# First norm's squares summed on GpSimd, its statistic's matmuls shrunk and moved, and the gates' projection moved ahead of y's transposes

## The chip, the cores and the metric

The kernel runs on the 8 cores of one Trainium2 chip, one sequence of the batch on each core, with no traffic between cores. The metric is the device time in microseconds of the slowest core; lower is better.

## The reference

Two layers; each has a token-mixing sub-layer and a gated feed-forward one. What the change touches is the first RMS norm of a layer and what follows it:

```python
def rms_norm(x, g):
    xf = x.astype(jnp.float32)
    y = xf * lax.rsqrt(jnp.mean(xf * xf, axis=-1, keepdims=True) + EPS)
    return (y * g.astype(jnp.float32)).astype(x.dtype)
...
    h = rms_norm(x, norm1_g) * (1 + scale1) + shift1
    proj = h @ w_in
    ...
    # pooling (A), chunkwise retention (B), gated linear attention (C) on the columns of proj
    gate_logits = (g_a @ gla_wa2 + gla_ba).astype(jnp.float32)      # g_a: 16 columns of proj
    ...
    mixed = jnp.concatenate([y_pool, y_ret, y_gla], axis=-1) @ w_out
    x = x + gate1 * mixed
    # second norm, W_up, causal conv of width 3, silu(gate) * value, W_down, residual
```

The width is 1024, the sequence 2048 tokens, the feed-forward width 2816.

## The kernel before

x lives in SBUF for the whole run, transposed: features on the 128 partitions in 8 slices (KC), tokens along the free axis, in 8 blocks ("duos") of 256 tokens. Weights of a layer come by DMA while the work before runs.

**The mixer.** `pe_iter`, `act_iter`, `dve_iter` and `pool_iter` are one iteration each of a software pipeline on TensorE, ScalarE, VectorE and GpSimd; t runs from -4 to 17 (for layer 1, t = -4 and -3 run inside the last product with W_down of layer 0). Iteration t does the attention of chunk t (128 tokens), the projections of chunk c = t+1, and, at a slower pace, the output projection of the duo two chunks back (`pe_wo`). The order on each engine is the order of the code; semaphores carry everything else.

Every second iteration (t even, up to 10) prepares a coming duo's first norm. ScalarE squares x into `sq` (line 1078, bf16, 128x2048). At the end of `pe_iter` TensorE multiplies the 8 slices of `sq` by a matrix of 1/1024, which sums over partitions and slices into `ps[4]` (line 838). At the start of iteration t+1 ScalarE takes Ln (line 1036) and, after the gates' softplus (lines 1042 and 1044), Exp (line 1052), which gives `rstd`. GpSimd multiplies x by it into `xn` (line 539), ahead of its update of the state, `R` (line 545) and the bf16 copy of it (line 547). VectorE scales and shifts `xn` into `hT` in iteration t+2 (line 1315).

Also every second iteration (t even, up to 12) TensorE projects the gates' 16 columns for a duo into `ps[5]` (line 831, near the end, ahead of line 838); ScalarE copies them to `gaT` (line 1103, its last act in the iteration), and `pe_iter` of t+1 multiplies them by `wa2b` (line 705) right after the scores.

**Order on TensorE in an iteration:** scores (line 697), gate logits (705), first half of the output projection (677), in layer 0 modulation products (634), state product (735), outputs (746 and 747), projection of rotary q and k (668) into `ps[5]`, cumulative sums (683, 685), further projections (668), second half of the output projection (677), pooling (792, 793), transposes of q and k (802, waits for v_qkg, line 1342), a projection (668), transposes of y (811), pooling's mix (815), a projection (668), and in even iterations lines 831 and 838.

**Order on VectorE:** mask (1307), residual (1299), in even iterations `hT` (1315), state sum `tmpR` (1324), rotary (1328 and 1329 out of PSUM, 1331 and 1332 from SBUF and SBUF to `qkt`), sum of squares of the heads (1335), y's normalisation (1338), gates on q and k (1342), y's product (1345), residual (1299), copies (1351, 1353, 1361).

**Order on GpSimd:** table `F` (534; printed of iteration t at its start), `xn` (539, odd iterations), `R` (545), `Rbf` (547), in layer 0 the issue of modulation weights' DMAs (469), `kpad` (559, waits for line 1342), and for t = -1, 0, 1 the scaling of rows of W_out (567). SyncE's loads of W_out's staging buffers and of x's duos 4 to 7 wait for those scalings (lines 426 and 427, then 395).

`ps01` is one PSUM tensor of two banks; scores fill it, then the outputs use columns 0 to 383 of each bank (`O01`).

Of the kernel before, what the change touches and what calls it, by code (L numbers as in the profile page):

```python
# [138 lines left out]
def build(nc):  # L139
# [190 lines left out]
    def sems(text):  # L330
        return [Tally(nc, n) for n in text.split()]
# [15 lines left out]

    g_h2, g_am, g_zero, g_F, g_n1, g_R, g_rbf, g_kp, g_wo, g_n2, g_act, g_last = sems("g_h2 g_am g_zero g_F g_n1 g_R g_rbf g_kp g_wo g_n2 g_act g_last")

# [20 lines left out]
    def in_c(t): return 0 <= t + 1 < 16  # L370
    def in_w(t): return 2 <= t < 18
    def st_duo(t): return t // 2 + 2 if t % 2 == 0 and 0 <= t // 2 + 2 < 8 else None
# [154 lines left out]
    def pool_iter(e, l, t):  # L527
# [3 lines left out]
        if 0 <= t + 2 < 16:  # L531
# [3 lines left out]
                                   fac.unsqueeze(1).unsqueeze(3).broadcast_to([128, 2, 8, 24]), ALU.mult))  # L535
        if st_duo(t - 1) is not None:
            du = 8 * l + st_duo(t - 1)
            e.wait_ge(a_rstd.sem, du + 1)
            g_n1.up(e.tensor_tensor(xn, X[:, du % 8], rstd.unsqueeze(1).broadcast_to([128, KC, 256]), ALU.mult))  # L539
        if 13 <= t < 16:  # L540
            pool_n2(e, l, t - 13)
        if in_t(t):
            e.wait_ge(v_tmp.sem, g + 1); e.wait_ge(a_eb.sem, g + 1)
            e.wait_ge(g_rbf.sem, g); e.wait_ge(g_zero.sem, l + 1)
            g_R.up(e.tensor_tensor(R, tmpR, G[:, t % 2].unsqueeze(2).broadcast_to([128, 4, 96]), ALU.mult))  # L545
            e.wait_ge(g_R.sem, g + 1); e.wait_ge(p_o.sem, g)
# [8 lines left out]
        if in_c(t):  # L555
            e.wait_ge(v_rot.sem, n + 1); e.wait_ge(v_qkg.sem, n + 1); e.wait_ge(p_ds.sem, nn(n))

            for a in range(2):
                ins = e.tensor_copy(kpad[:, 4 * a:4 * a + 4, :].rearrange("p (b h) d -> p b (h d)", h=2).rearrange("p b (x d) -> p b x d", d=64)[:, :, 0:4:3, 0:48],
                                    qkt[:, 8 * a + 4:8 * a + 8, 0:48].rearrange("p (b h) d -> p b h d", h=2))  # L560
            g_kp.up(ins)
        if -1 <= t <= 1:
            for i in ((0, 1), (2, 3), (4,))[t + 1]:
                k = WSC[i]
                sc = col(("pscale", l), k, 1) if k < 2 else col(("gng", l), k - 5, 1)
                e.wait_ge(d_wst[i % 2].sem, 16 * ((3, 2)[i % 2] * l + i // 2 + 1))
# [8 lines left out]
    def pool_ffn(e, l):  # L575
        e.wait_ge(p_wo.sem, 32 * (l + 1)); e.wait_ge(v_x.sem, 64 * (l + 1)); e.wait_ge(a_pm.sem, 16 * (l + 1)); e.wait_ge(g_rbf.sem, 16 * (l + 1))
        for hf in range(2):
# [22 lines left out]
            for m in range(8):  # L600
# [13 lines left out]
                if r == 1 and m == 0:  # L614
                    for i in range(43, 48):
                        pool_am(e, i)
                if r == 1 and m == 4:
                    pool_iter(e, 1, -4)
                    pool_iter(e, 1, -3)
            if r == 3:  # L620
# [67 lines left out]
    def pe_iter(e, l, t):  # L688
# [22 lines left out]
        if in_w(t):  # L711
# [4 lines left out]
            e.wait_ge(v_qkg.sem, 16 * l + min(t, 15) + 1)  # L716
            if st_duo(t - 1) is not None:
                e.wait_ge(a_ln.sem, 8 * l + st_duo(t - 1) + 1)
            e.wait_ge(a_pm.sem, 16 * l + min(t, 16))
# [10 lines left out]
        if in_t(t):  # L730
# [17 lines left out]
            p_o.up(ins)  # L748

        if in_c(t):  # L750
            if t == -1:
# [19 lines left out]
            e.wait_ge(v_qkg.sem, n); e.wait_ge(a_pm.sem, nn(g))  # L771
            if st_duo(t - 1) is not None:
                e.wait_ge(a_ln.sem, 8 * l + st_duo(t - 1) + 1)
            pe_proj(e, c, 1408, 1792, 4, p_qkg)
# [24 lines left out]
        if in_c(t):  # L799
# [21 lines left out]
        if in_c(t):  # L821
            pe_proj(e, c, 2192, 2576, 3, p_gg)

        if ga_duo(t) is not None:
            if t == -2:
                e.wait_ge(d_win.sem, 128 * (l + 1))
            e.wait_ge(v_h.sem, 8 * l + ga_duo(t) + 1)
            e.wait_ge(v_x.sem, n_x(l, t, 1))
            e.wait_ge(v_rb.sem, nn(n + 1 if in_c(t) else 0))
            for k in range(KC):  # L830
                ins = e.matmul(ps[5][:, 0:256], Win[:, k, 2176:2304], hT[:, ga_duo(t) % 2, k, :], start=(k == 0), stop=(k == KC - 1))  # L831
            p_ga.up(ins)

        if st_duo(t) is not None:
            e.wait_ge(a_sq.sem, 8 * l + st_duo(t) + 1)
            e.wait_ge(v_qkg.sem, nn(n + 1 if in_c(t) else 0)); e.wait_ge(a_pm.sem, nn(g + 1))
            for k in range(KC):
                ins = e.matmul(ps[4][:, 0:256], onesb, sq[:, k, :], start=(k == 0), stop=(k == KC - 1))  # L838
            p_st.up(ins)

# [38 lines left out]
    def pe_down(e, l, hf):  # L879
        r = 2 * l + hf  # L880
        for m in range(8):
# [15 lines left out]
            if hf == 0 and m < 4:  # L897
                if m == 0:
                    e.wait_ge(v_conv.sem, 44 * r + 44)
                pe_n2(e, l, 4 + m)  # L900
            if r == 1 and m == 3:
                e.wait_ge(v_conv.sem, 88)
                pe_iter(e, 1, -4)
                pe_iter(e, 1, -3)

# [123 lines left out]
    def act_iter(e, l, t):  # L1029
        g = 16 * l + t  # L1030
        c = t + 1
        n = 16 * l + c
        if st_duo(t - 1) is not None:
            du = 8 * l + st_duo(t - 1)
            e.wait_ge(p_st.sem, du + 1); e.wait_ge(a_rstd.sem, du)
            a_ln.up(e.activation(lnv, ps[4][:, 0:256], AF.Ln, bias=epsc, scale=1.0))
        if in_c(t):
# [11 lines left out]
        if st_duo(t - 1) is not None:  # L1049
            du = 8 * l + st_duo(t - 1)  # L1050
            e.wait_ge(a_ln.sem, du + 1); e.wait_ge(g_n1.sem, du)
            a_rstd.up(e.activation(rstd, lnv, AF.Exp, scale=-0.5))  # L1052
# [44 lines left out]
        if in_c(t):  # L1097
            e.wait_ge(p_gg.sem, n + 1)
            a_sgg.up(e.activation(sg[:, c % 2, 384:768], ps[3][:, 0:384], AF.Silu))
            e.activation(junk, onec, AF.Exp)  # L1100
        if ga_duo(t) is not None:
            e.wait_ge(p_ga.sem, 8 * l + ga_duo(t) + 1); e.wait_ge(p_gl.sem, nn(n + 1 if in_c(t) else 0))
            a_ga.up(e.copy(gaT[0:16, :], ps[5][0:16, 0:256]))

# [338 lines left out]
```

## Time and profile before

| | us |
|---|---|
| median of 3 runs | 1629.63 (1628.62 to 1630.8) |
| the profiled execution, slowest core | 1629.34 |
| its span (core 4) | 1628.1 |
| spans of the other cores | 1615.9 to 1628.0 |
| TensorE busy | 1507.0 (93%) |
| VectorE, ScalarE, GpSimd busy | 1038.4, 759.9, 726.4 |
| granted TensorE clock, mean of the cores | 0.992 to 0.996 |

TensorE is busy in 93% of the span, so only what shortens its stream or one of its gaps can shorten the run; the other engines matter through what they release for it.

### The profile page before, as it was taken

The numbers are of one execution on the slowest core, as the hardware profiler recorded it, in microseconds if no ns is written. First come the engines' busy times: TensorE is split into PE (matmuls) and PEld (weight loads), VectorE is DVE, ScalarE is ACT, GpSimd is POOL, SyncE is SP. The second block draws the span as 40 slices with busy tenths as digits, with TensorE's granted clock in tenths as the row PEclk, the third lists the DMA queues.
The fourth block names the chain that finished last, engine by engine and source line by source line (L and its number), as shares of the span: only waits on it lengthen the run. The fifth ranks groups of instructions, "written<-read, shape, count | busy, mean of one in ns | idle before, by whom it ended". The sixth has DMA issues, their size and how long they took to land.

```text
span 1628.0 us, 29196 instructions; the slowest of 8 cores (1615.9 to 1628.1 us)
## 1 busy us (share of the span) xinstructions
PE 1507.0 (93%) x10240; PEld 884.1 (54%) x10240; DVE 1038.4 (64%) x1452; ACT 759.9 (47%) x1201; POOL 726.4 (45%) x574
## 2 busy tenths in 40 slices
PE   1388999999999999999998999999999999999998
PEld 1266777775444444444445777777544444444457
DVE  6255666657777427999225666666777732888744
ACT  4244555564666414666205555656454430445422
POOL 2364433365777454776517423337344441344301
PEclk9999999999999999999999999999999999999999
DMA  9974320007767546665593000002444442644262
GB/s 277 182 180 109 54 46 15 2 1 153 155 153 155 103 113 122 151 142 130 95 151 85 2 2 2 2 2 40 88 77 74 74 86 41 112 77 79 43 165 115
DMA packets 40077, 148.59 MB, mean 91 GB/s; under 512 B 5248, under 2 KB 5632, under 8 KB 38016
## 3 DMA queue, kind: packets, MB, share of 16 engines
q0 software_dynamic: 26112, 90.27, 33.2%
q1 hardware_dynamic: 13392, 54.10, 10.4%
q10 hardware_dynamic: 432, 2.36, 0.4%
q8 instruction: 87, 1.43, 0.3%
q14 instruction: 54, 0.44, 0.1%
HBM read 228.57 MB, written 8.39 MB: 146 GB/s over the span
## 4 chain that ended last, share of the span: by engine, by line
PE 72%; DVE 11%; DMA 7%; issue 4%; ACT 3%; POOL 2%; DVEq 0%; ACTq 0%; SPq 0%; POOLq 0%
PE ps L875 28%; PE ps L668 15%; PE ps L895 11%; PE ps L677 6%; DVE arena L1397 4%; PE ps L955 3%; DMA arena<-ada_w 3%; DVE arena L1400 3%; DMA arena<-w_in 2%; DVE arena L1399 2%; DMA arena<-w_down 1%; PE ps L802 1%; PE ps L838 1%; PE ps L831 1%; DMA arena<-ada_t 1%
## 5 line engine op out<-in xcount | busy, mean ns | idle before, releaser
L875 PE MATMUL ps<-arena 128*128 128x512 bf16 x2784 | 605.3, 379 | 3.4 <-DVE arena L1400 3.0
L875 PEld LDWEIGHTS ps<-arena 128*128 128x128 bf16 x2784 | 271.2, 98 | 336.4 <-issue 15.3
L587 POOL TENSOR_TENSOR arena<-arena 128x1024 bf16<-128x1024 f32 x88 | 208.1, 2364 | 277.7 <-ACT arena L1157 277.7
L668 PE MATMUL ps<-arena 128*128 128x384 bf16 (+1 forms) x1792 | 301.0, 320 | 0.4 <-issue 0.3
L1397 DVE SCALAR_TENSOR_TENSOR arena<-ps,arena 128x1023 f32<-128x1023 f32 x176 | 225.0, 1278 | 93.7 <-ACT arena L1149 93.5
L1149 ACT ACTIVATE arena<-ps,arena 128x1024 f32<-128x1024 f32 x176 | 212.3, 1206 | 144.2 <-PE ps L875 144.1
L1400 DVE SCALAR_TENSOR_TENSOR arena<-ps,arena 128x1022 f32<-128x1022 f32 x176 | 224.9, 1278 | 9.4 <-issue 0.2
L668 PEld LDWEIGHTS ps<-arena 128*128 128x128 bf16 x1792 | 172.1, 100 | 88.2 <-issue 3.1
L895 PE MATMUL ps<-arena 128*128 128x512 bf16 x924 | 202.6, 381 | 3.6 <-DMA arena<-w_down 3.0
L1416 DVE SCALAR_TENSOR_TENSOR arena<-ps,arena 128x512 f32<-128x512 f32 (+2 forms) x80 | 50.7, 643 | 218.4 <-PE ps L895 156.6
L895 PEld LDWEIGHTS ps<-arena 128*128 128x128 bf16 x924 | 90.6, 98 | 112.4 <-issue 6.5
L677 PE MATMUL ps<-arena 128*128 128x256 bf16 x1024 | 121.5, 272 | 7.7 <-issue 4.5
L1157 ACT ACTIVATE arena<-arena 128x1024 f32<-128x1024 f32 x88 | 92.8, 1055 | 61.8 <-DVE arena L1400 61.8
L573 POOL TENSOR_TENSOR arena<-arena 128x1024 f32<-128x1024 f32 x48 | 112.7, 2355 | 13.0 <-DMA arena<-ada_t 10.3
L677 PEld LDWEIGHTS ps<-arena 128*128 128x128 bf16 x1024 | 98.9, 98 | 24.6 <-issue 10.5
L539 POOL TENSOR_TENSOR arena<-arena 128x2048 f32<-128x2048 f32 x16 | 72.5, 4530 | 81.5 <-ACT arena L1052 81.5
L519 POOL TENSOR_TENSOR arena<-arena 128x2048 f32<-128x2048 f32 x16 | 73.7, 4609 | 50.2 <-ACT arena L1027 35.2
L1299 DVE SCALAR_TENSOR_TENSOR arena<-ps,arena 128x256 f32<-128x256 f32 x128 | 55.5, 477 | 42.8 <-PE ps L677 42.6
L1307 DVE TENSOR_TENSOR arena<-ps,arena 128x1024 bf16<-128x1024 f32 x32 | 39.2, 1225 | 62.9 <-PE ps L697 62.9
L1399 DVE TENSOR_TENSOR arena<-arena 128x2 f32<-128x2 f32 x88 | 73.2, 832 | 9.2
L545 POOL TENSOR_TENSOR arena<-arena 128x384 f32<-128x384 f32 x32 | 27.2, 850 | 116.2 <-DVE arena L1324 116.2
L1148 ACT COPY arena<-ps 128x2 f32<-128x2 f32 x88 | 14.3, 162 | 133.6 <-PE ps L875 133.6
(174 smaller groups left out, 1848.4 us busy)
## 6 DMA issues: line engine op xcount, KB each, us to landing
arena<-w_up POOLq DMA_DIRECT2D x88, 512.0 KB, 5.4
arena<-ada_t SPq DMA_DIRECT2D x48, 512.0 KB, 4.4
arena<-w_down POOLq DMA_DIRECT2D x32, 704.0 KB, 8.5
arena<-w_in POOLq DMA_DIRECT2D x16, 644.0 KB, 18.8
arena<-ada_w SPq DMA_DIRECT2D x16, 512.0 KB, 14.4
arena<-ada_w POOLq DMA_DIRECT2D x32, 256.0 KB, 6.1
outT<-arena SPq DMA_DIRECT2D x7, 1024.0 KB, 3.9
arena<-xT SPq DMA_DIRECT2D x6, 1024.0 KB, 13.9
```

The lines of the kernel that those rows point to most:

```text
L519: g_n2.up(e.tensor_tensor(dst, X[:, du], rstd.unsqueeze(1).broadcast_to([128, KC, 256]), ALU.mult))
L573: g_am.up(e.tensor_tensor(adar[i % 3], adar[i % 3], crow, ALU.mult))
L587: g_act.up(e.tensor_tensor(actb[:, j, :], Y[:, j % 2, 0, :], Y[:, j % 2, 1, :], ALU.mult))
L668: ins = e.matmul(ps[bank][:, 0:c1 - c0], hT[:, c // 2 % 2, k, 128 * (c % 2):128 * (c % 2) + 128], Win[:, k, c0:c1], start=(k == 0), stop=( ...
L677: ins = e.matmul(ps[4 + b][:, 256 * i:256 * i + 256], Wout[:, k, (m0 + i) * 128:(m0 + i + 1) * 128], yT[:, (t - 2) // 2 % 2, k, :], start= ...
L875: ins = e.matmul(pair(u)[:, 512 * tb:512 * tb + 512], wu[:, J % 3, k, 128 * q:128 * q + 128], src[:, k, :], start=(k == 0), stop=(k == KC ...
L895: ins = e.matmul(ps[6 + tb], w[:, j, :], actb[:, j, 512 * tb:512 * tb + 512], start=(j == 0), stop=(j == NJ - 1))
L1149: a_y.up(e.activation(Y[:, j % 2, q, :], pair(u)[:, :], AF.Identity, bias=col(("cb", l), ch, 1), scale=col(("cw", l), 88 + ch, 1)))
L1157: a_silu.up(e.activation(Y[:, J % 2, 1, :], Y[:, J % 2, 1, :], AF.Silu))
L1397: chain(e, e.scalar_tensor_tensor(Yb[:, 1:1024], P[:, 0:1023], col(("cw", l), 44 + ch, 1), Yb[:, 1:1024], ALU.mult, ALU.add))
L1399: e.tensor_tensor(Yb[:, 0:2], Yb[:, 0:2], halc[:, :, ch], ALU.add)
L1400: v_conv.up(e.scalar_tensor_tensor(Yb[:, 2:1024], P[:, 0:1022], col(("cw", l), ch, 1), Yb[:, 2:1024], ALU.mult, ALU.add))
```

## The change

Three things. (1) After `kpad`, `pool_iter` of an even t calls the new `pool_sqs`: GpSimd adds the 8 slices of `sq` pairwise, in three adds (4 + 4 slices into `sqa`, in f32, 2 + 2, 1 + 1 into `sqs`, in bf16). The statistic's matmuls shrink from 8 of 256 columns to 2 of 128, into the free columns of `ps01` (`S01`), and move from the end of iteration t to iteration t+1, behind the outputs; so Ln moves behind the softplus, and `xn` behind `R` and `Rbf`. (2) The gates' projection moves ahead of y's transposes, and its evacuation ahead of pooling's. (3) For layer 1, t = -4 and -3 run after different pieces of the product with W_down. Waits on `a_ln` move to the scores of two iterations later.

```diff
+    sqa = arena[:, nb0 + 4096:nb0 + 8192].bitcast(F32).rearrange("p (k t) -> p k t", k=4)
+    sqs = arena[:, RLIM - 512:RLIM].bitcast(BF16)
...
+    S01 = ps01[:, :].rearrange("p (b c) -> p b c", b=2)[:, :, 384:512]
...
@@ pool_iter
-        if st_duo(t - 1) is not None:
-            du = 8 * l + st_duo(t - 1)
-            e.wait_ge(a_rstd.sem, du + 1)
-            g_n1.up(e.tensor_tensor(xn, X[:, du % 8], rstd.unsqueeze(1).broadcast_to([128, KC, 256]), ALU.mult))
         if 13 <= t < 16:
             pool_n2(e, l, t - 13)
...
             g_rbf.up(e.tensor_copy(Rbf[:, (t + 1) % 2], R))
+        if st_duo(t - 1) is not None:
+            du = 8 * l + st_duo(t - 1)
+            e.wait_ge(a_rstd.sem, du + 1); e.wait_ge(g_sqs.sem, du + 1)
+            g_n1.up(e.tensor_tensor(xn, X[:, du % 8], rstd.unsqueeze(1).broadcast_to([128, KC, 256]), ALU.mult))
...
             g_kp.up(ins)
+        if st_duo(t) is not None:
+            pool_sqs(e, 8 * l + st_duo(t))
         if -1 <= t <= 1:
...
+    def pool_sqs(e, du):
+
+        e.wait_ge(a_sq.sem, du + 1)
+        g_ps.up(e.tensor_tensor(sqa, sq[:, 0:4, :], sq[:, 4:8, :], ALU.add))
+        e.wait_ge(g_ps.sem, 2 * du + 1)
+        g_ps.up(e.tensor_tensor(sqa[:, 0:2, :], sqa[:, 0:2, :], sqa[:, 2:4, :], ALU.add))
+        e.wait_ge(g_ps.sem, 2 * du + 2); e.wait_ge(p_st.sem, du)
+        g_sqs.up(e.tensor_tensor(sqs, sqa[:, 0, :], sqa[:, 1, :], ALU.add))
...
-                if r == 1 and m == 4:
-                    pool_iter(e, 1, -4)
-                    pool_iter(e, 1, -3)
+                if r == 1 and m in (3, 4):
+                    pool_iter(e, 1, m - 7)
@@ pe_iter
+            if st_duo(t - 2) is not None:
+                e.wait_ge(a_ln.sem, 8 * l + st_duo(t - 2) + 1)
             for q in range(4):
                 ins = e.matmul(ps01[:, 256 * q:256 * q + 256], kT[:, q, :], qz[:, q, :, :], start=True, stop=True)
...
             p_o.up(ins)
 
+        if st_duo(t - 1) is not None:
+            e.wait_ge(g_sqs.sem, 8 * l + st_duo(t - 1) + 1)
+            for b in range(2):
+                ins = e.matmul(S01[:, b, :], onesb, sqs[:, 128 * b:128 * b + 128], start=True, stop=True)
+            p_st.up(ins)
+
         if in_c(t):
...
             pe_proj(e, c, 1024, 1408, 2, p_gr)
 
+        if ga_duo(t) is not None:
+            if t == -2:
+                e.wait_ge(d_win.sem, 128 * (l + 1))
+            e.wait_ge(v_h.sem, 8 * l + ga_duo(t) + 1)
+            e.wait_ge(v_x.sem, n_x(l, t, 1))
+            e.wait_ge(v_rb.sem, nn(n + 1 if in_c(t) else 0))
+            for k in range(KC):
+                ins = e.matmul(ps[5][:, 0:256], Win[:, k, 2176:2304], hT[:, ga_duo(t) % 2, k, :], start=(k == 0), stop=(k == KC - 1))
+            p_ga.up(ins)
+
         if in_t(t):
             e.wait_ge(v_y.sem, g + 1); e.wait_ge(a_pool.sem, g + 1)
...
             pe_proj(e, c, 2192, 2576, 3, p_gg)
-
-        if ga_duo(t) is not None:
...
-        if st_duo(t) is not None:
-            e.wait_ge(a_sq.sem, 8 * l + st_duo(t) + 1)
-            e.wait_ge(v_qkg.sem, nn(n + 1 if in_c(t) else 0)); e.wait_ge(a_pm.sem, nn(g + 1))
-            for k in range(KC):
-                ins = e.matmul(ps[4][:, 0:256], onesb, sq[:, k, :], start=(k == 0), stop=(k == KC - 1))
-            p_st.up(ins)
...
@@ pe_down
-            if r == 1 and m == 3:
+            if r == 1 and m in (3, 4):
                 e.wait_ge(v_conv.sem, 88)
-                pe_iter(e, 1, -4)
-                pe_iter(e, 1, -3)
+                pe_iter(e, 1, m - 7)
@@ act_iter
-        if st_duo(t - 1) is not None:
-            du = 8 * l + st_duo(t - 1)
-            e.wait_ge(p_st.sem, du + 1); e.wait_ge(a_rstd.sem, du)
-            a_ln.up(e.activation(lnv, ps[4][:, 0:256], AF.Ln, bias=epsc, scale=1.0))
         if in_c(t):
...
         if st_duo(t - 1) is not None:
             du = 8 * l + st_duo(t - 1)
+            e.wait_ge(p_st.sem, du + 1); e.wait_ge(a_rstd.sem, du)
+            a_ln.up(e.activation(lnv.rearrange("p (b t) -> p b t", b=2), S01, AF.Ln, bias=epsc, scale=1.0))
             e.wait_ge(a_ln.sem, du + 1); e.wait_ge(g_n1.sem, du)
             a_rstd.up(e.activation(rstd, lnv, AF.Exp, scale=-0.5))
...
+        if ga_duo(t) is not None:
+            e.wait_ge(p_ga.sem, 8 * l + ga_duo(t) + 1); e.wait_ge(p_gl.sem, nn(n + 1 if in_c(t) else 0))
+            a_ga.up(e.copy(gaT[0:16, :], ps[5][0:16, 0:256]))
         if in_t(t):
             e.wait_ge(p_pm.sem, g + 1)
```

## Rows read from the trace of the kernel before

**Rows 1.** The page: busy time by engine, and one of its costliest groups.

```profile
PE 1507.0 (93%) x10240; PEld 884.1 (54%) x10240; DVE 1038.4 (64%) x1452; ACT 759.9 (47%) x1201; POOL 726.4 (45%) x574
...
L573 POOL TENSOR_TENSOR arena<-arena 128x1024 f32<-128x1024 f32 x48 | 112.7, 2355 | 13.0 <-DMA arena<-ada_t 10.3
```

**Rows 2.** Timeline (start us, length us), TensorE, layer 1, t = 4 and 5.

```profile
939.51 0.60 PE L697 MATMUL ps<-arena 128*128 128x256 bf16 x4
...
940.03 1.91 PE L677 MATMUL ps<-arena 128*128 128x256 bf16 x16
...
956.11 1.04 PE L838 MATMUL ps<-arena 128*128 128x256 bf16 x8
956.99 0.60 PE L697 MATMUL ps<-arena 128*128 128x256 bf16 x4
958.01 0.24 PE L705 MATMUL ps<-arena 128*128 128x192 bf16 x1 [0.42 <-ACT arena L1103]
958.65 1.91 PE L677 MATMUL ps<-arena 128*128 128x256 bf16 x16 [0.40 <-issue]
...
961.41 1.46 PE L668 MATMUL ps<-arena 128*128 128x384 bf16 x8
...
970.37 0.61 PE L802 MATMUL ps<-arena 128*128 128x128 bf16 x8
...
973.86 0.60 PE L697 MATMUL ps<-arena 128*128 128x256 bf16 x4
```

**Rows 3.** Timeline, GpSimd, layer 1, t = 5 (line 539) and t = 6.

```profile
959.67 4.53 POOL L539 TENSOR_TENSOR arena<-arena 128x2048 f32<-128x2048 f32 x1 [6.43 <-ACT arena L1052]
...
980.65 0.83 POOL L545 TENSOR_TENSOR arena<-arena 128x384 f32<-128x384 f32 x1 [9.36 <-DVE arena L1324]
981.67 0.54 POOL L547 CAST arena<-arena 128x384 bf16<-128x384 f32 x1 [0.19 <-POOL arena L545]
985.81 1.17 POOL L559 COPY arena<-arena 128x192 bf16<-128x192 bf16 x2 [3.60 <-DVE arena L1342]
```

**Rows 4.** Timeline, VectorE, layer 1: one row each of t = 4, 5 and 6.

```profile
942.04 0.88 DVE L1299 SCALAR_TENSOR_TENSOR arena<-ps,arena 128x256 f32<-128x256 f32 x2 [0.60 <-PE ps L677]
...
964.39 0.82 DVE L1331 TENSOR_TENSOR arena<-arena 128x192 bf16<-128x192 f32 x1 [0.24 <-DVE arena L1329]
...
979.77 0.55 DVE L1324 TENSOR_TENSOR arena<-ps,arena 128x384 f32<-128x384 f32 x1
```

**Rows 5.** Timelines of GpSimd, VectorE and TensorE, layer 0, t = 1.

```profile
116.40 4.53 POOL L539 TENSOR_TENSOR arena<-arena 128x2048 f32<-128x2048 f32 x1 [0.26 <-ACT arena L1052]
...
119.67 1.48 DVE L1331 TENSOR_TENSOR arena<-arena 128x192 bf16<-128x192 f32 x1 [0.24 <-DVE arena L1329]
121.07 0.97 DVE L1332 TENSOR_TENSOR arena<-arena 128x192 bf16<-128x192 f32 x1
121.97 0.94 DVE L1335 TENSOR_REDUCE arena<-arena 128x8 f32<-128x768 f32 x1
...
125.38 0.61 PE L802 MATMUL ps<-arena 128*128 128x128 bf16 x8 [1.32 <-DVE arena L1342]
```

**Rows 6.** Timelines, first iterations of layer 1: GpSimd's tables, TensorE's first projection.

```profile
858.97 1.65 POOL L534 TENSOR_TENSOR arena<-arena 128x384 f32<-128x384 f32 x2
...
860.12 2.55 PE L668 MATMUL ps<-arena 128*128 128x384 bf16 x8
```

**Rows 7.** Timelines, layer 0, t = 0 to 2: GpSimd, SyncE's queue, TensorE.

```profile
109.67 5.67 POOL L567 TENSOR_SCALAR arena<-arena 128x1024 bf16<-128x1024 f32 x2
...
112.96 3.38 SPq L395 DMA_DIRECT2D arena<-xT  x4
...
136.47 0.35 PE L634 MATMUL ps<-arena 128*128 128x1 bf16 x8 [0.27 <-DMA arena<-ada_w]
```

**Rows 8.** Timeline, TensorE, layer 0, t = 13.

```profile
331.10 0.24 PE L705 MATMUL ps<-arena 128*128 128x192 bf16 x1 [1.29 <-ACT arena L1103]
```

**Rows 9.** Timeline, TensorE, layer 0's last product, behind line 838's matmuls for duo 0.

```profile
817.13 38.15 PE L895 MATMUL ps<-arena 128*128 128x512 bf16 x176 [1.12 <-DMA arena<-w_down]
```

More of the change, by code:

```diff
@@ L346, in build @@
         "v_n2 v_hal v_conv v_dn v_ob")
-    g_h2, g_am, g_zero, g_F, g_n1, g_R, g_rbf, g_kp, g_wo, g_n2, g_act, g_last = sems("g_h2 g_am g_zero g_F g_n1 g_R g_rbf g_kp g_wo g_n2 g_act g_last")
+    g_h2, g_am, g_zero, g_F, g_ps, g_sqs, g_n1, g_R, g_rbf, g_kp, g_wo, g_n2, g_act, g_last = sems("g_h2 g_am g_zero g_F g_ps g_sqs g_n1 g_R g_rbf g_kp g_wo g_n2 g_act g_last")
     def nn(value):
@@ L716, in pe_iter @@
             e.wait_ge(v_qkg.sem, 16 * l + min(t, 15) + 1)
-            if st_duo(t - 1) is not None:
-                e.wait_ge(a_ln.sem, 8 * l + st_duo(t - 1) + 1)
             e.wait_ge(a_pm.sem, 16 * l + min(t, 16))
@@ L771, in pe_iter @@
             e.wait_ge(v_qkg.sem, n); e.wait_ge(a_pm.sem, nn(g))
-            if st_duo(t - 1) is not None:
-                e.wait_ge(a_ln.sem, 8 * l + st_duo(t - 1) + 1)
             pe_proj(e, c, 1408, 1792, 4, p_qkg)
@@ L822, in pe_iter @@
             pe_proj(e, c, 2192, 2576, 3, p_gg)
-        if ga_duo(t) is not None:
[L825 to L829, printed above, removed]
-            for k in range(KC):
-                ins = e.matmul(ps[5][:, 0:256], Win[:, k, 2176:2304], hT[:, ga_duo(t) % 2, k, :], start=(k == 0), stop=(k == KC - 1))
-            p_ga.up(ins)
-        if st_duo(t) is not None:
-            e.wait_ge(a_sq.sem, 8 * l + st_duo(t) + 1)
-            e.wait_ge(v_qkg.sem, nn(n + 1 if in_c(t) else 0)); e.wait_ge(a_pm.sem, nn(g + 1))
-            for k in range(KC):
-                ins = e.matmul(ps[4][:, 0:256], onesb, sq[:, k, :], start=(k == 0), stop=(k == KC - 1))
-            p_st.up(ins)
     def pe_ffn(e, l):
@@ L1032, in act_iter @@
         n = 16 * l + c
-        if st_duo(t - 1) is not None:
-            du = 8 * l + st_duo(t - 1)
-            e.wait_ge(p_st.sem, du + 1); e.wait_ge(a_rstd.sem, du)
-            a_ln.up(e.activation(lnv, ps[4][:, 0:256], AF.Ln, bias=epsc, scale=1.0))
         if in_c(t):
@@ L1100, in act_iter @@
             e.activation(junk, onec, AF.Exp)
-        if ga_duo(t) is not None:
-            e.wait_ge(p_ga.sem, 8 * l + ga_duo(t) + 1); e.wait_ge(p_gl.sem, nn(n + 1 if in_c(t) else 0))
-            a_ga.up(e.copy(gaT[0:16, :], ps[5][0:16, 0:256]))
     def act_ffn(e, l):
```

## The prediction

> **What bounds the kernel now.** I read the page first: TensorE is busy in 93% of the span [rows 1], so each microsecond has to come out of its stream or its gaps. The mixer is where the change works, so I read its timelines next, TensorE first, counting from an iteration's scores. In layer 1 an even iteration takes 956.99 - 939.51 = 17.48 us and ends with the eight statistic matmuls, which hold TensorE for 956.99 - 956.11 = 0.88 us. The odd one takes 973.86 - 956.99 = 16.87 us. Its output projection starts 1.66 us after the scores, against 0.52 us in the even one: 1.14 us of waiting, first for the gates' copy (line 1103), then for Ln (the row says "issue") [rows 2]. The rest is a full stream. Layer 0 has the same pattern, plus modulation products. The other engines matter only through the last operand of each product. The closest of these is v_qkg, for which the transposes of q and k (line 802) wait.
>
> **The even iteration** loses the eight matmuls: -0.88 us. The gates' projection only changes its place. It now needs the second residual (line 1299), which VectorE finishes ahead of it in these rows' pattern.
>
> **The three adds on GpSimd** cost, for 1024 elements, 2.36 us [rows 1]; for 512 and 256 I take 1.13 and 0.6 us, from the line through 384 elements at 0.83 us [rows 3] and 1024, and 0.2 us for each of the two waits (0.19 in the same rows): 4.5 us. A lower end is 4.2 us, an upper one 5 us if VectorE disturbs them. They start behind kpad, which ends 985.81 + 1.17 - 973.86 = 13.1 us after the scores, and end at 17.6 us, that is 1.0 us into the next iteration, where the small matmuls want them at 3.3 us. In the steady loop they hide. Where that cover is missing comes below.
>
> **The odd iteration, freed.** Both waits go: -1.14 us. Two matmuls of half the columns come: one of the eight takes 0.88 / 8 = 0.11 us, so two halves are 0.11 us; I take 0.13 us. The rotary projection (line 668), at 961.41 - 956.99 = 4.42 us, then starts at 3.41 us. Freed, the transposes would start at 970.37 - 956.99 - 1.14 + 0.13 = 12.37 us.
>
> **The odd iteration, what is late next.** Line 1331 on VectorE comes 964.39 - 961.41 = 2.98 us behind the projection's start, so it will want to start at 6.39 us [rows 2, 4]. The moved `xn` starts behind Rbf. The residual starts 2.53 us after the scores (942.04 - 939.51) and lasts 0.88 us, so tmpR (line 1324) starts at about 3.33; `R` follows 980.65 - 979.77 = 0.88 us later, at 4.21; Rbf starts 1.02 us after that and lasts 0.54 us [rows 3, 4]. `rstd` is there by then: Ln and Exp need about 1 us behind matmuls that end at 3.6. So `xn` starts at 5.78 us, 0.6 us ahead of line 1331, and ends at 10.31 us (4.53 us). What that does is to be seen in layer 0, t = 1 [rows 5]: line 1331, with both inputs in SBUF, started at 119.67 while `xn` ran from 116.40, took 1.48 us for 192 elements (384 take 0.55 us in line 1324 [rows 4]), and ended at 121.15, 0.2 us behind `xn` (120.93). Line 1332 then waited in the same way for `R`. The transposes followed 125.38 - 120.93 = 4.45 us behind the end of `xn`. Here nothing follows `xn`, so line 1332 saves about 0.6 us (0.97 against some 0.35): 3.83 us. The transposes start at 10.31 + 3.83 = 14.14 us, 1.77 us later than they could. The odd iteration becomes 16.87 - 1.14 + 0.13 + 1.77 = 17.63 us: +0.76 us. An even and an odd iteration together give back 0.88 and cost 0.76: -0.12 us. In layer 0 the modulation products shift both `R` and line 1331, so the same holds. There are five such pairs (t = 2 to 11) in each layer: -1.2 us. The bounds per odd iteration are 0 (no overlap) and 2.4 us (line 1332 held as well).
>
> A rule of the Trainium skill says what these rows show ("SBUF — State Buffer", section Who interferes with whom): a VectorE instruction with two SBUF inputs and a GpSimd instruction that reads SBUF exclude each other, and whoever starts first keeps the ports until it ends. By that rule, the trace agrees. It also says that the order of issue decides, which is the first rival.
>
> **The start of layer 1.** There the adds have no cover. The small matmuls now stand ahead of the first projection (line 668 at 860.12). GpSimd reaches duo 1's squares behind its first table (858.97 + 0.83 = 859.80), so `sqs` is ready at 864.3, and the projection starts at about 864.5: +4.4 us [rows 6]. TensorE stands idle for it and the projection ran at 2.55 us instead of 1.46 after a shorter gap [rows 2, 6]; I add 0.5 us. Sum +4.9 us (bounds 3.5 and 6).
>
> **t = 0 and 1.** Here GpSimd scales W_out's rows behind the adds: two instructions, 5.67 us [rows 7]. In layer 1, t = 0 saves 0.88 us. In t = 1 the scalings then last until about 7.1 us, table, `R` and Rbf until 9.5, `xn` until 14.0; y's product (line 1345, two SBUF inputs) waits for it, and y's transposes come some 1.2 us late. Together +0.3 us.
>
> **Layer 0, t = 0 to 2.** A queue decides. SyncE issues the last of W_out and x's duos 4 to 7 (4 MB) when the first scaling of t = 0 is done (109.67 + 2.84 = 112.5; the issue at 112.96). The modulation weights of t = 2 are issued behind `xn` of t = 1 and land last, at 136.47, where TensorE waits for them [rows 7]. The adds go in ahead of that scaling, and of `xn` too: the whole train is 4.5 us later, and TensorE with it: +4.5 us. Whatever t = -2 to 1 save in layer 0 disappears in this wait. Bounds: 0, if the modulation weights land independently of x, and 5.5 us.
>
> **t = 13.** No statistic is left, but the gates' copy came late: 1.29 us of waiting [rows 8]. That goes; what follows next is the swish of line 1099, 0.2 us by my estimate. -1.1 us in each layer, -2.2 us.
>
> **The last product of layer 0.** The eight matmuls of duo 0 go, but TensorE behind them waits 1.12 us for w_down anyway [rows 9]; the two new ones stand behind the next piece: +0.1 us. Duo 0 and 1 of layer 0 run while W_in loads; I cost them at nothing, and what they cost beyond it the wait of t = 2 takes.
>
> **Sum.** -1.2 + 4.9 + 0.3 + 4.5 - 2.2 + 0.1 = +6.4 us on an execution of 1629.34 us: 1635.7 us. That execution is 0.3 us under the median of the three runs, so I forecast a median of 1636.0 us.
>
> **Rivals.** (a) Line 1331 slips in ahead of `xn`. The margin is 0.6 us in a chain of five estimated steps; were `xn` to start 0.6 us later (a slower `R`, a later `rstd`), line 1331 would run ahead of it and VectorE would not wait. The ten odd iterations then cost 1.77 us less each: 1636.0 - 17.7 = 1618.3 us. For it: the small margin. Against it: every row behind it is steady from iteration to iteration. Chance 0.14. (b) The adds are covered where I charge them: the modulation weights of t = 2 land without regard to the train of x (-4.5 us), or layer 1's start costs its lower bound and the odd stall is 0.3 us shorter (-4.4 us). 1631.5 us, chance 0.22. For it: 16 DMA engines serve both queues. Against it: the weights were issued 10 us after the train and landed last. (c) My forecast, 1632.9 to 1640 us, chance 0.56. (d) Line 1332 is held too, or the adds delay kpad: +0.6 us in ten iterations, 1642 us, chance 0.08.
>
> **How the numbers follow.** A measurement of this kernel can tell about 0.2%, 3.3 us, from no change. Faster by more than that is (a) and a few hundredths of the rest: 0.16. Within it is most of (b): 0.20. Slower is (c), (d) and the rest of (b): 0.64. The range of 8 in 10 must leave out no more than 2 in 10: 1621 to 1643 us leaves out (a) in its centre and the end of (d). The range of the likeliest case alone is 1632 to 1641 us.
>
> **What would show it.** In the profile after: line 1331 in odd iterations takes about 4 us and ends 0.2 us behind line 539; line 802 waits for line 1342 in all ten, 1.8 us each; no wait of line 705 for line 1103; the projection of layer 1's first iteration starts 4 to 5 us after the gates' logits; line 634 of t = 2 comes 4 to 5 us later. Even iterations in layer 1 take 16.6 us, odd ones 17.6. It is wrong if line 1331 takes 0.4 us in odd iterations, or if line 395's second group is issued near its old time.

## The result, and the profile after

| | before | after |
|---|---|---|
| median, the same chip | 1629.94 us (10 runs) | 1637.73 us (10 runs) |
| ratio after / before, 95% interval | | 1.0053 (1.0035 to 1.007) |
| profiled execution, its span | 1629.34, 1628.1 | 1636.56, 1635.3 |

The change made the kernel slower by 0.53%, 7.8 us; the forecast was 6.4 us. Of every kernel, some executions run longer at a lower granted clock on some cores; ratios and intervals leave them out, medians do not. The page of the profile after, in the order of [rows 1]:

```profile
PE 1491.8 (91%) x10144; PEld 873.7 (53%) x10144; DVE 1069.5 (65%) x1452; ACT 765.9 (47%) x1201; POOL 789.0 (48%) x622
```

TensorE is busy 15 us less and the run is longer. VectorE has the same 1452 instructions and is busy 31 us longer: some of them last longer, and the steady loop shows which. The line numbers are now those of the kernel after: 713 scores, 721 gate logits, 691 output projection, 767 statistic, 682 projection, 820 transposes of q and k, 833 gates' projection, 1339 and 1340 the rotary lines that were 1331 and 1332, 551 `xn`.

**The steady loop.** TensorE's timeline in layer 1, t = 4 and 5, and the scores of t = 6, as [rows 2]:

```profile
949.48 0.60 PE L713 MATMUL ps<-arena 128*128 128x256 bf16 x4
...
966.08 0.60 PE L713 MATMUL ps<-arena 128*128 128x256 bf16 x4
966.52 0.25 PE L721 MATMUL ps<-arena 128*128 128x192 bf16 x1
966.60 1.91 PE L691 MATMUL ps<-arena 128*128 128x256 bf16 x16
...
969.37 0.28 PE L767 MATMUL ps<-arena 128*128 128x128 bf16 x2
...
980.11 0.61 PE L820 MATMUL ps<-arena 128*128 128x128 bf16 x8 [1.51 <-DVE arena L1350]
...
983.60 0.60 PE L713 MATMUL ps<-arena 128*128 128x256 bf16 x4
```

The even iteration takes 16.60 us (17.48 before), the odd one 17.52 (16.87 before, 17.63 forecast). Both waits of the odd one are gone, the small matmuls run without a wait, and then TensorE stands 1.51 us for v_qkg. The reason is in the timelines of GpSimd and VectorE in the same iteration, as [rows 3, 4]:

```profile
962.56 2.12 POOL L578 TENSOR_TENSOR arena<-arena 128x1024 f32<-128x1024 bf16 x1
964.83 1.27 POOL L580 TENSOR_TENSOR arena<-arena 128x512 f32<-128x512 f32 x1
966.30 0.72 POOL L582 TENSOR_TENSOR arena<-arena 128x256 bf16<-128x256 f32 x1 [0.20 <-POOL arena L580]
...
971.77 4.52 POOL L551 TENSOR_TENSOR arena<-arena 128x2048 f32<-128x2048 f32 x1
```

```profile
972.45 4.05 DVE L1339 TENSOR_TENSOR arena<-arena 128x192 bf16<-128x192 f32 x1 [0.24 <-DVE arena L1337]
976.42 0.35 DVE L1340 TENSOR_TENSOR arena<-arena 128x192 bf16<-128x192 f32 x1
```

`xn` starts 5.69 us after the scores (5.78 forecast), line 1339 starts at 6.37 (6.39), takes 4.05 us for 192 elements and ends 0.2 us behind `xn`. The transposes follow at 14.03 us (14.14).

**The start of layer 1**, TensorE as in [rows 6]:

```profile
859.97 1.03 PE L833 MATMUL ps<-arena 128*128 128x256 bf16 x8 [1.43 <-DVE arena L1424]
861.96 0.24 PE L721 MATMUL ps<-arena 128*128 128x192 bf16 x1 [0.95 <-ACT arena L1100]
867.63 0.37 PE L767 MATMUL ps<-arena 128*128 128x128 bf16 x2 [5.44 <-POOL arena L582]
868.29 2.72 PE L682 MATMUL ps<-arena 128*128 128x384 bf16 x8 [0.28 <-issue]
...
881.47 0.60 PE L713 MATMUL ps<-arena 128*128 128x256 bf16 x4
```

TensorE waits 5.44 us for the last of GpSimd's three adds, and the projection behind them then takes 2.72 us for eight matmuls that take 1.46 at full clock (2.55 in this place before). The view of busy time by stretch (stretch, its length, busy time of PE, PEld, DVE, ACT and POOL, granted clock, DMA share, GB/s) shows it, first before, then after:

```profile
860.00:868.00 8.00, 8.00 (x48) 5.02 (x46) 3.86 (x4) 3.96 (x10) 5.15 (x2) 0.85 0.59 123
868.00:875.00 7.00, 4.96 (x55) 3.66 (x55) 3.97 (x7) 3.91 (x8) 5.94 (x4) 1.00 0.15 45
```

```profile
860.00:868.00 8.00, 1.61 (x11) 0.88 (x11) 0.00 (x0) 2.49 (x4) 7.65 (x10) 0.68 0.94 226
868.00:875.00 7.00, 6.72 (x30) 4.30 (x30) 2.91 (x4) 1.59 (x5) 4.79 (x2) 0.63 0.03 6
```

After the idle 5.44 us the granted clock is 0.68 and 0.63 in these two stretches, where before it was 0.85 and 1.00: a good part of the projections runs at the lower level, 1.2 GHz.

**Layer 0, t = 1 and 2**, as [rows 7]: SyncE's queue, TensorE.

```profile
117.49 2.35 SPq L399 DMA_DIRECT2D arena<-xT  x4
```

```profile
140.47 0.35 PE L648 MATMUL ps<-arena 128*128 128x1 bf16 x8 [0.88 <-DMA arena<-ada_w]
```

Behind the adds and the scaling, x's train is issued at 117.49 (before 112.96) and the last modulation product runs at 140.47 (before 136.47): the issue is 4.5 us later and the product 4.0.

**The account.** Starts on TensorE at five points of the two profiled executions, which cut each into six stretches. Before, the scores of t = 3 in layer 0 and of t = 14, the gates' projection of layer 1, the scores of its t = 0 and its t = 14:

```profile
154.56 0.60 PE L697 MATMUL ps<-arena 128*128 128x256 bf16 x4
...
347.51 0.60 PE L697 MATMUL ps<-arena 128*128 128x256 bf16 x4
...
856.71 0.49 PE L831 MATMUL ps<-arena 128*128 128x256 bf16 x3 [1.43 <-DVE arena L1416]
...
872.05 0.60 PE L697 MATMUL ps<-arena 128*128 128x256 bf16 x4
...
1111.60 0.60 PE L697 MATMUL ps<-arena 128*128 128x256 bf16 x4
```

After (the gates' projection and t = 0 stand above):

```profile
157.75 0.49 PE L713 MATMUL ps<-arena 128*128 128x256 bf16 x3
...
348.44 0.60 PE L713 MATMUL ps<-arena 128*128 128x256 bf16 x4
...
1119.77 0.49 PE L713 MATMUL ps<-arena 128*128 128x256 bf16 x3
```

| stretch | forecast | measured, slowest core | measured, mean of the 8 cores |
|---|---|---|---|
| to the scores of t = 3, layer 0 | +3.6 (4.5 - 0.88) | +3.2 | +3.3 |
| t = 3 to 13, layer 0 | -0.8 | -2.3 | -2.3 |
| to the gates' projection of layer 1 | +0.1 | +2.3 | +0.9 |
| from there to the scores of t = 0 | +4.9 | 21.50 - 15.34 = +6.2 | +6.4 |
| t = 0 to 13, layer 1 | -1.4 | -1.2 | -1.3 |
| the rest | 0 | -1.0 | +0.1 |
| sum | +6.4 | +7.2 | +7.2 |

The slowest core is core 4 before and core 1 after. The means are over the same two executions, cut at the same five points on each core.

### The profile page after: what moved, and what is told of

It is laid out like the page before. It is cut to its first block, busy times and chain, and to the rows that moved or that the text cites. A ratio compares the mean times of both kernels' runs of the same rounds, so it can differ in the third digit from the quotient of the medians.

```text
span 1635.3 us, 29091 instructions; the slowest of 8 cores (1620.4 to 1635.3 us)
## 1 busy us (share of the span) xinstructions
PE 1491.8 (91%) x10144; PEld 873.7 (53%) x10144; DVE 1069.5 (65%) x1452; ACT 765.9 (47%) x1201; POOL 789.0 (48%) x622
## 3 DMA queue, kind: packets, MB, share of 16 engines
q10 hardware_dynamic: 432, 2.36, 0.4%
## 4 chain that ended last, share of the span: by engine, by line
PE 66%; DVE 14%; issue 7%; DMA 6%; POOL 4%; ACT 3%; SPq 0%; DVEq 0%; ACTq 0%; POOLq 0%
PE ps L886 27%; PE ps L682 12%; PE ps L906 11%; PE ps L691 5%; DVE arena L1405 4%; DMA arena<-ada_w 3%; PE ps L965 3%; DVE arena L1408 3%; DVE arena L1407 2%; DMA arena<-w_down 1%; PE ps L820 1%; DMA arena<-ada_t 1%; DVE arena L1343 1%; PE ps L677 1%; PE ps L833 1%
## 5 line engine op out<-in xcount | busy, mean ns | idle before, releaser
L563 POOL COPY arena<-arena 128x192 bf16<-128x192 bf16 x64 | 33.5, 550 | 87.8 <-DVE arena L1350 87.8
```

## The experiments

Four kernels ran on one chip (before there: 1627.88 us), four on another (before there: 1627.67 us). Times are medians; ratios are against before on the same chip, and kernels of different chips are compared by these.

**1. `xn` out of line 1339's way.** The kernel after, with `xn` behind `kpad` from t = 3 on.

```diff
             g_rbf.up(e.tensor_copy(Rbf[:, (t + 1) % 2], R))
-        if st_duo(t - 1) is not None:
+        if st_duo(t - 1) is not None and t < 3:
...
             g_kp.up(ins)
+        if st_duo(t - 1) is not None and t >= 3:
+            du = 8 * l + st_duo(t - 1)
+            e.wait_ge(a_rstd.sem, du + 1); e.wait_ge(g_sqs.sem, du + 1)
+            g_n1.up(e.tensor_tensor(xn, X[:, du % 8], rstd.unsqueeze(1).broadcast_to([128, KC, 256]), ALU.mult))
```

> The kernel after, with xn of the odd iterations from t = 3 on issued behind kpad instead of ahead of it (nothing is left out). Theory (ports): in the kernel after, VectorE's line of the rotary that has both inputs in SBUF (before's 1331) starts 6.37 us after the scores and lasts 4.05 us, because xn started at 5.68; with xn behind kpad it takes 0.36 us, the transposes of q and k start at 12.4 instead of 14.03 us, and an odd iteration of layer 1 takes 15.9 instead of 17.52 us. Ten such iterations: -16.6 us against 1637.7, so 1621 us, 0.995 of before. Rival (VectorE is late by its own new order, or the chain behind the moved Ln is what holds the transposes): odd iterations stay at 17.5 us and the time at 1637 us. Second rival (xn is now so late that hT of the next even iteration, at 3.3 us, waits for it): odd iterations 15.9, even ones longer than 16.6 us by the overlap.

Measured: 1621.87 us, ratio 0.9952 (0.9927 to 0.9978). TensorE, VectorE and GpSimd in layer 1, t = 5 (scores at 956.00; lines 824, 1343 and 569 are the transposes, the rotary line and `xn`):

```profile
968.35 0.61 PE L824 MATMUL ps<-arena 128*128 128x128 bf16 x8
```

```profile
962.37 0.36 DVE L1343 TENSOR_TENSOR arena<-arena 128x192 bf16<-128x192 f32 x1 [0.24 <-DVE arena L1341]
```

```profile
968.45 4.52 POOL L569 TENSOR_TENSOR arena<-arena 128x2048 f32<-128x2048 f32 x1
```

The line wants to start at the same 6.37 us and takes 0.36 us instead of 4.05. The transposes start at 12.35 us without a wait and the odd iteration takes 15.84 us, 1.68 less. In layer 0 the five odd iterations take 1.37 to 1.68 us less each. All ten together are 15.7 us shorter in the two traces; the ratio fell from 1.0053 in the kernel after by 1.01%, 16.4 us. The price of the changed place of `xn` is shown, in its size too.

**2. `xn` in four pieces at its new place.** This tells whether the delay goes by the running instruction or by GpSimd's work as a whole.

```diff
-            g_n1.up(e.tensor_tensor(xn, X[:, du % 8], rstd.unsqueeze(1).broadcast_to([128, KC, 256]), ALU.mult))
+            for k in range(0, KC, 2):
+                ins = e.tensor_tensor(xn[:, k:k + 2], X[:, du % 8, k:k + 2], rstd.unsqueeze(1).broadcast_to([128, 2, 256]), ALU.mult)
+            g_n1.up(ins)
```

> The kernel after, with xn computed by four GpSimd instructions of 128x512 instead of one of 128x2048, at the same place (nothing is left out). Theory (a VectorE instruction with two SBUF inputs waits for the end of the GpSimd instruction that is running, and gets in between two): pieces of about 1.2 us; the rotary's first SBUF line waits at most for one piece, the second for one more, so they end near 7 and 8.3 us instead of 10.42 and 10.7 us; the transposes of q and k start at 12.4 us and odd iterations take 15.9 us. Ten of them -16.6 us, and y's product in t = 1 waits 1 piece instead of the whole: 1620 to 1622 us. Rival (VectorE is slow or held for as long as GpSimd works through xn, however it is cut): the line still lasts about 4 us or more, time 1637 to 1640 us.

Measured: 1626.13 us, ratio 0.9976 (0.9952 to 1.0). Layer 1, t = 5 (scores at 955.72):

```profile
961.41 5.18 POOL L552 TENSOR_TENSOR arena<-arena 128x512 f32<-128x512 f32 x4
```

```profile
962.09 0.80 DVE L1341 TENSOR_TENSOR arena<-arena 128x192 bf16<-128x192 f32 x1 [0.24 <-DVE arena L1339]
962.81 1.42 DVE L1342 TENSOR_TENSOR arena<-arena 128x192 bf16<-128x192 f32 x1
```

Line 1341 waits for the rest of the running piece, 1342 for one more piece, and both get in ahead of the others: VectorE waits for an instruction, not for the engine's queue. The odd iteration is 15.84 us, as forecast. The total missed by 4 to 6 us. The largest part is in t = 2 of layer 1, which took 21.86 us (18.01 in the kernel after):

```profile
905.56 2.64 PE L693 MATMUL ps<-arena 128*128 128x256 bf16 x16 [3.47 <-POOL arena L575]
```

In t = 1 the four pieces take 5.66 us instead of 4.51 and the iteration itself is 1.8 us shorter, so W_out's last scaling (line 575), which stands behind them, ends 3.55 us after the scores of t = 2 (1.32 in the kernel after). The output projection waits for it and then takes 2.64 instead of 1.91 us. Layer 0's t = 2 took 30.05 us (28.32). From t = 0 to the scores of t = 3 layer 1 is 2.2 us longer than in the kernel after, where nothing was to be lost, and the ten odd iterations gave 15.7 us instead of 16.6. Together that is 3.1 us of the miss; the rest is not traced. In t = 1 and 2 GpSimd has no slack.

**3. The adds only where they are covered.** The kernel after, but for the duos prepared at t = -4, -2 and 0 of each layer TensorE does its eight matmuls at the end of the iteration, as before. This tests the two edge terms, +4.5 and +4.9.

```diff
+    def eight(l, t): return l in (0, 1) and t in (-4, -2, 0)
...
-        if st_duo(t) is not None:
+        if st_duo(t) is not None and not eight(l, t):
...
+        if st_duo(t) is not None and eight(l, t):
...
+            for k in range(KC):
+                ins = e.matmul(ps[4][:, 0:256], onesb, sq[:, k, :], start=(k == 0), stop=(k == KC - 1))
+            p_st.up(ins)
```

> The kernel after, but in t = -4, -2 and 0 of both layers the statistic is made as before, by eight matmuls at the end of the iteration, without GpSimd's adds; from t = 2 on it is the kernel after's. Theory: from line 831's matmuls to the scores of t = 0 in layer 1 took 14 to 15.3 us before and 20 to 21.8 us after, because TensorE waits for the three adds and then runs at a lower clock; that goes back to 14 to 15 us (-6.4). In layer 0 x's loads of duos 4 to 7 are issued 4.5 us earlier again and the modulation product of t = 2 with them (-4). t = 1 of layer 1 loses its wait for xn (-1), t = 0 regains the eight matmuls (+0.8), t = 2 no longer waits for the scaling of W_out (-1.4). Sum -12: 1625.7 us. Rival for layer 0 (the weights of t = 2 land by themselves): -8: 1629.7 us. Rival for layer 1 (its start is set by the product of W_down and its loads): -5.6: 1632 us.

Measured: 1625.38 us, ratio 0.9977 (0.9955 to 0.9998). From the gates' projection of layer 1 to the scores of t = 0 it takes 865.16 - 849.85 = 15.3 us, as before (15.34), and the last modulation product of t = 2 stands where it stood, since x's train is issued at its old time (112.97):

```profile
849.85 1.03 PE L838 MATMUL ps<-arena 128*128 128x256 bf16 x8 [1.43 <-DVE arena L1439]
...
865.16 0.60 PE L716 MATMUL ps<-arena 128*128 128x256 bf16 x4
```

```profile
112.97 3.23 SPq L402 DMA_DIRECT2D arena<-xT  x4
```

```profile
135.65 0.35 PE L651 MATMUL ps<-arena 128*128 128x1 bf16 x8 [0.89 <-DMA arena<-ada_w]
```

The sum came out as expected, but one part did not: t = 1 of layer 1 took 18.06 us instead of 16.47. Without the adds `xn` starts earlier there, holds line 1339's counterpart for 3.1 us, and TensorE waits 2.67 us for v_qkg; t = 2 then takes 16.60, since the scaling is ready. The line of the wait:

```profile
895.10 0.61 PE L825 MATMUL ps<-arena 128*128 128x128 bf16 x8 [2.67 <-DVE arena L1365]
```

**4. The gates' move alone**, in the kernel before; ScalarE's copy of the gates moves with the projection.

```diff
+        if ga_duo(t) is not None:
...
+            p_ga.up(ins)
         if in_t(t):
             e.wait_ge(v_y.sem, g + 1); e.wait_ge(a_pool.sem, g + 1)
...
             pe_proj(e, c, 2192, 2576, 3, p_gg)
-        if ga_duo(t) is not None:
...
-            p_ga.up(ins)
```

> The kernel before, with the gates' projection and its evacuation moved as in the change and nothing else. Theory: the gate logits no longer wait for the copy of the gates (0.6 us in each odd iteration), the output projection still waits for Ln, which now starts right behind the last swish, so 0.4 us per odd iteration is gained in twelve of them, and 1.1 us in t = 13 of each layer: -4.8 - 2.2 = -7 us against 1629.9: 1623 us. Rival (Ln is as late as before and takes the whole gain): only t = 13 gains, 1627.7 us.

Measured: 1631.49 us, ratio 1.0009 (0.9986 to 1.0031): no difference that the interval can tell, where 1623 was expected. ScalarE and TensorE, layer 1 at the start of t = 5 (scores at 957.92):

```profile
957.81 1.28 ACT L1103 ACT_TABLE_LOAD   x1
...
959.21 0.46 ACT L1036 ACTIVATE arena<-ps,arena 128x256 f32<-128x256 f32 x1
```

```profile
959.92 1.91 PE L677 MATMUL ps<-arena 128*128 128x256 bf16 x16 [1.32 <-ACT arena L1036]
```

The gates' projection no longer stands between the last projection and the scores, so the swish of that projection and the table load behind it (1.28 us) come later against the scores. Ln starts at 1.29 us instead of 0.67, and the output projection, which waits for Ln, at 2.00 instead of 1.66. The wait for the gates' copy goes and a longer one for Ln takes its place. In the whole change that wait is gone too, as Ln has moved.

**5. The other half alone:** the kernel after with gates' projection and copy at their old places.

```diff
-        if ga_duo(t) is not None:
...
-            p_ga.up(ins)
         if in_t(t):
             e.wait_ge(v_y.sem, g + 1); e.wait_ge(a_pool.sem, g + 1)
...
             pe_proj(e, c, 2192, 2576, 3, p_gg)
+        if ga_duo(t) is not None:
...
+            p_ga.up(ins)
```

> The kernel after, with the gates' projection and its evacuation back at their places of before (nothing else). Measured so far: moving them alone, in the kernel before, gave 1.0009, because Ln then starts at 1.30 us instead of 0.68 behind the later swish and its table load, and the output projection of odd iterations waited for it until 2.00 instead of 1.66 us. Theory: in the kernel after, Ln is out of that place, so the gates' move is worth its own wait: with it undone, the gate logits of odd iterations start at 1.0 instead of 0.44 us and everything behind them, xn and the late transposes too, comes 0.6 us later; t = 13 waits 1.1 to 1.3 us again. Eleven odd iterations and two of t = 13: +6.6 + 2.4 = +9 us on 1637.7: 1647 us. Rival (the odd iterations are bound by the chain through xn, and the gates' wait hides in it): only t = 13 returns, +2.4: 1640 us.

Measured: 1657.13 us, ratio 1.0182 (1.0168 to 1.0196); slower as expected, but by 19.4 us over the median of the kernel after (21 by the ratios) instead of 9. TensorE and ScalarE, t = 5 of layer 1 (scores at 974.40):

```profile
976.29 0.24 PE L721 MATMUL ps<-arena 128*128 128x192 bf16 x1 [1.29 <-ACT arena L1112]
```

```profile
975.70 0.34 ACT L1112 CAST arena<-ps 16x256 bf16<-16x256 f32 x1
```

The eight statistic matmuls (0.88 us) had covered the swish and its table load: before, where they stood, the logits waited 0.42 us [rows 2], and in t = 13, which has none, 1.29 us [rows 8]. With them gone and the gates' copy still behind that load (974.29 to 975.57), the logits start 1.45 us later than in the kernel after and the output projection 1.81 us later (2.33 against 0.52 us). `xn` and the transposes are 1.81 us later too (7.50 and 15.84 us), and the odd iteration takes 19.33 us. Ten times 1.81 us and twice 1.1 us for t = 13 are the 20 us; the expected text had 0.6 us for each odd iteration. The two parts of the change are worth what they are only together: each takes away a wait that the other uncovers.

**6. Which edge costs what:** as 3, but with the adds kept for the duo of t = 0.

```diff
-    def eight(l, t): return l in (0, 1) and t in (-4, -2, 0)
+    def eight(l, t): return l in (0, 1) and t in (-4, -2)
```

> As edges_eight, but the eight matmuls only for t = -4 and -2; t = 0 has GpSimd's adds, as in the kernel after. It tells layer 0's queue from layer 1's start. Theory: layer 1's start (from line 831's matmuls to the scores of t = 0) is the 14 to 15.3 us of edges_eight, but in layer 0 the issue of x's duos 4 to 7 is 4.5 us later again and the modulation product of t = 2 with it: +4 against edges_eight, and in layer 1 t = 0 to 2 take as long as in the kernel after: +1 to 1.5. 1625.4 + 5.3 = 1630.7 us, 1.001 of before. Rival (the queue in layer 0 costs nothing by itself; the late start of layer 0 did): +1.3: 1626.7 us.

Measured: 1629.74 us, ratio 1.0015 (1.0005 to 1.0024), the total that was expected. Now x's train is issued at 115.16 and the last modulation product runs at 138.27:

```profile
115.16 2.37 SPq L402 DMA_DIRECT2D arena<-xT  x4
```

```profile
138.27 0.35 PE L651 MATMUL ps<-arena 128*128 128x1 bf16 x8 [0.87 <-DMA arena<-ada_w]
```

Layer 1 starts without the delay, as in 3 (859.14 to 873.02, 13.9 us), and its t = 0 to 2 are together 1.1 us shorter than in 3, where 1 to 1.5 us longer was expected. So what 6 lost against 3, 0.38% or 6 us by the ratios (4.4 by the medians), lies in layer 0. In the mean of the 8 cores the scores of t = 3 there come 6.4 us later than in 3 (3.6 on the slowest cores). The stretch from t = 14 to layer 1 grew by 1.6 us (5.7 on the slowest cores), and its wait for w_down is not explained, as told below. The adds of a single duo, ahead of one scaling, are enough to delay the train.

**7. Both remedies, 1 and 3**, and **8. the same with `xn` of t = -3, -1 and 1 in four pieces**, against what 3 showed in t = 1.

> xn_behind_kpad and edges_eight together, nothing left out. If the two costs are independent, the ratios multiply out of the kernel after's 1.0053: 1.0053 - 0.0101 - 0.0076 = 0.9876 of before, 1608 to 1610 us. Rival (the one uncovers the other, for instance because layer 0 is held by its loads again): 0.991 or more, 1615 us.

> behind_and_edges, with xn of t = -3, -1 and 1 in four instructions of 128x512 at its place of the kernel after. In edges_eight xn in t = 1 of layer 1 held the rotary's SBUF line for 3.1 us, the transposes waited 2.67 us, and TensorE then ran 3 us at half its clock: 18.06 us for t = 1. In four pieces the line waits for one piece at most: t = 1 takes 15.5 to 16 us, -2 us, and in layer 0 the same where the loads leave it: 1606 to 1608 us. Rival (as in xn_in_four, where t = 1 became 1.8 us shorter and t = 2 3.9 us longer, because kpad and the scaling of W_out came behind a longer xn): no gain or a loss of 1 to 2 us.

Measured: 1609.45 us, ratio 0.9890 (0.9876 to 0.9904), and 1608.94 us, ratio 0.9875 (0.9858 to 0.9892). Seven is 1.1% faster than before and 1.6% faster than after, and the two remedies nearly add up (1.77% expected, 1.63% measured). TensorE in layer 1 of seven, scores of t = 0, 4 and 5: t = 0 to 2 take 17.03, 18.06 and 16.61 us, then 15.84 and 16.60 us follow each other.

```profile
862.52 0.60 PE L720 MATMUL ps<-arena 128*128 128x256 bf16 x4
...
930.06 0.60 PE L720 MATMUL ps<-arena 128*128 128x256 bf16 x4
...
946.66 0.60 PE L720 MATMUL ps<-arena 128*128 128x256 bf16 x4
```

Eight is not told apart from seven: t = 1 of layer 1 fell from 18.06 to 17.40 us only, where 15.5 to 16 was expected, and the intervals overlap.

## Why the prediction was right, and where its steps were not

**Even iterations** (-0.88 us): right, 16.60 us. **The adds**: 4.46 us from first to last with the waits between them, 4.5 forecast; inside it the first took 2.12 us, not 2.36, the others 1.27 and 0.72, not 1.13 and 0.6. In the steady loop they hide, as argued.

**The odd iteration**: right in mechanism and size in layer 1 (17.52 against 17.63). Experiments 1 and 2 show the mechanism itself: line 1339 alone 0.36 us, behind a running `xn` 4.05, behind a piece of it 0.80. The sign named a wait of 1.8 us for line 1342; it was 1.51 us in layer 1. In layer 0 the odd iterations rose by 0.46 us each on average, not 0.76: from 17.47, 17.40, 17.38, 17.18 and 16.91 to 17.82, 17.81, 17.90, 17.61 and 17.52. The step "the modulation products shift both `R` and line 1331, so the same holds" failed in its size. At t = 3 they shift line 1339 by 0.60 us (6.97 against 6.37) and `xn` by 0.3 (5.98 against 5.68), so more of `xn` is over when the line wants to start, and it takes 3.75 us instead of 4.05. That is most of the 1.5 us by which the second stretch came out better.

**The start of layer 1**: right in place, too small by 1.3 us. The first projection starts 868.29 - 859.97 = 8.32 us behind the gates' projection, against 860.12 - 856.71 = 3.41 before: +4.9 us where +4.4 was forecast. From that projection to the scores of t = 0 it takes 13.18 us against 11.93: +1.25 us where I had added 0.5 for the clock. The projection starts 6.3 us after the gates' logits, not 4 to 5, since the logits no longer stand behind the eight matmuls. Experiment 3 takes the adds away, and the stretch is back at 15.3 us.

**Layer 0's queue** (+4.5): right. The last modulation product came 4.0 us later; experiments 3 and 6 move it with x's train, from 135.65 at an issue of 112.97 to 138.27 at 115.16 and 140.47 at 117.49. But GpSimd issues the weights themselves, and the adds delay that issue too (122.69, 124.22 and 126.56 us in the same three), so these runs alone do not tell rival (b) from the forecast. Experiment 2 does. First the issue of the weights in the kernel after, then the train, the weights and the last product with `xn` in four pieces:

```profile
126.56 1.69 POOL L473 DMA_DIRECT2D arena<-ada_w  x3
```

```profile
116.99 2.78 SPq L399 DMA_DIRECT2D arena<-xT  x4
...
127.22 1.69 POOL L473 DMA_DIRECT2D arena<-ada_w  x3
...
139.73 0.35 PE L650 MATMUL ps<-arena 128*128 128x1 bf16 x8 [0.84 <-DMA arena<-ada_w]
```

There the train leaves 0.5 us earlier than in the kernel after and the weights 0.7 us later, and the product comes 0.7 us earlier: it follows the train. In the kernel before these three loads take 12.6 us (median) from issue to landing behind the train, and the three issued at 101.67 take 6.2. That part of rival (b), weights that land without regard to the train, has fallen.

**t = 2 of layer 1** was a step that missed: an even iteration was to save 0.88 us, and it took 18.01 us against 18.07. The output projection starts at 1.92 instead of 1.12 us, since the scaling of W_out, pushed back by adds, scalings and `xn` ahead of it, ends at 915.27:

```profile
915.87 1.91 PE L691 MATMUL ps<-arena 128*128 128x256 bf16 x16 [1.24 <-POOL arena L573]
```

I had followed the delayed scaling into `xn` and y's product but not into its own reader. **t = 0 and 1** together: -0.1 us against +0.3, with y's product held by `xn`, as forecast (3.50 us instead of 0.95). **t = 13**: 18.31 to 17.19 us, -1.1, right.

**The last product of layer 0** missed by 2.2 us: the slowest core waits 4.22 us for w_down there, against 1.12 [rows 9]. This wait varies between cores in every kernel of this study, from 0 to 5.0 us; its mean over the cores is 0.95 us in the profiled execution of before and 2.40 in that of after, but 0.60 in 3, 1.80 in 7. In the mean of the cores the stretch grew by 0.9 us only. Whether the change has a part in it stays open; no run was made for it.

**Rivals.** (a), line 1339 ahead of `xn`, did not happen: its margin of 0.6 us held in all ten iterations, and experiment 1 shows what it would have been worth: 16.4 us where 17.7 was worked out. (d) did not happen either: line 1340 takes 0.35 us. So 1636.0 came close to 1637.73 by its main terms. Part of the closeness is luck: on the slowest core its stretches missed by -0.4, -1.5, +2.2, +1.3, +0.2 and -1.0 us and partly cancelled.

## What to carry to other kernels

When an instruction of GpSimd is moved, look for what VectorE runs beside it at the new place: a VectorE instruction with two SBUF inputs that becomes ready just behind a long GpSimd instruction pays for nearly all of it (4.05 us behind one of 4.52), so the order of two starts 0.7 us apart decided 16 us here. Price the edges of a software pipeline by themselves: the same three adds cost nothing in the steady loop and some 10 us at the edges (4.0 and 6.2 us in the two places), and the old form can be kept there. When a product is taken away or moved, ask which wait on another engine it had covered: half of this change alone gave nothing, the other half alone cost 1.8%.

## What the runs showed of the hardware that I had not expected

The delay of a VectorE instruction by GpSimd goes by single instructions, as the text on record ahead of experiment 2 had it; its price was new. With `xn` in four pieces of some 1.3 us, two VectorE lines got in between them at 0.80 and 1.42 us, and the four pieces took 5.18 us (5.66 in t = 1) instead of 4.52. The Trainium skill ("SBUF — State Buffer", section Who interferes with whom) says that whoever starts first keeps the ports until it ends; by experiment 2, the trace agrees, with the instruction as the unit.

TensorE's clock was still low well into busy work: behind 5.44 us of idle the first eight matmuls of the projection took 2.72 us instead of 1.46, and the mean granted clock from 868 to 875 us was 0.63, so most of it ran at the lower level, 1.2 GHz. Before, with waits of 1.43 and 0.84 us in that place, the same eight took 2.55 us, but the clock was back at 1.00 in that stretch. In experiment 3 a wait of 2.67 us was followed by projections of 1.91 and 2.33 us, at a mean granted clock of 0.66 from 895 to 900 us.
